# A hybrid encoder layer on eight cores: order of ScalarE's work and PSUM banks in the last stage, delays in the first head, and a mask product of half the columns

**Profiler page.** How to read it: one execution, slowest core, us unless ns; L and a number is a source line. 1 busy time by engine, 2 the same in 40 slices (tenths; PEclk the granted TensorE clock), 3 DMA queues, 4 the chain that set the end, 5 groups by cost and what they waited for, 6 DMA issues and landing times.

```text
span 2118.9 us, 57065 instructions; the slowest of 8 cores (2104.5 to 2118.9 us)
## 1 busy us (share of the span) xinstructions
PE 1982.2 (94%) x16482; PEld 1250.2 (59%) x16768; DVE 1255.7 (59%) x3514; ACT 1150.1 (54%) x2435; POOL 905.5 (43%) x1561
## 2 busy tenths in 40 slices
PE   2778899999999999999999999999999999999987
PEld 1455666766766766776776776775444444444443
DVE  2676667657657658658657666755425244255465
ACT  2567766776776776785786776775510110101243
POOL 3765566557556557547547556642100000000010
PEclk7899999999999999999999999999999999999999
DMA  9964254244345426316326425523270311211011
GB/s 193 203 158 131 69 109 114 75 97 107 87 80 124 97 51 152 74 57 136 92 73 130 94 67 134 135 65 102 41 121 11 61 33 28 46 26 21 11 80 80
DMA packets 127950, 188.63 MB, mean 89 GB/s; under 512 B 13088, under 2 KB 84000, under 8 KB 127136
## 3 DMA queue, kind: packets, MB, share of 16 engines
q0 software_dynamic: 35872, 73.54, 21.2%
q1 hardware_dynamic: 91776, 111.43, 17.5%
HBM read 226.21 MB, written 32.24 MB: 122 GB/s over the span
## 4 chain that ended last, share of the span: by engine, by line
PE 82%; DVE 5%; issue 5%; ACT 3%; DMA 3%; POOL 1%; DVEq 0%; ACTq 0%; another core or an unknown queue 0%; POOLq 0%; SPq 0%
PE psum L743 15%; PE psum L649 12%; PE psum L596 11%; PE psum L479 9%; PE psum L470 9%; PE psum L461 8%; PE psum L758 6%; PE psum L518 2%; DMA xt<-x_own 2%; DVE x L1331 1%; DMA W<-w_in 1%; PE psum L787 1%; ACT PT L904 1%; DVE tz L1355 1%; ACT tz L1009 1%
## 5 line engine op out<-in xcount | busy, mean ns | idle before, releaser
L904 ACT ACTIVATE PT<-psum 128x512 bf16<-128x512 f32 x1152 | 685.0, 602 | 366.6 <-PE psum L596 255.4
L649 PE MATMUL psum<-Vx,PT 128*128 128x129 bf16 x4352 | 419.6, 220 | 33.6 <-ACT PT L904 15.6
L649 PEld LDWEIGHTS psum<-Vx,PT 128*128 128x128 bf16 x4352 | 324.5, 98 | 174.8 <-issue 39.2
L596 PE MATMUL psum<-QTz,KT 128*128 128x256 bf16 x2176 | 415.1, 272 | 5.9 <-ACT PT L904 2.5
L743 PE MATMUL psum<-mixT,Wgu 128*128 128x512 bf16 (+1 forms) x1728 | 324.8, 346 | 3.3 <-issue 1.3
L470 PE MATMUL psum<-W,hTo 128*128 128x512 bf16 x960 | 310.8, 383 | 15.9 <-DMA W<-w_in 9.0
L479 PE MATMUL psum<-W,hTo 128*128 128x512 bf16 x1000 | 311.3, 383 | 2.5
L461 PE MATMUL psum<-W,hTt 128*128 128x448 bf16 x1024 | 296.5, 355 | 0.0
L994 ACT ACTIVATE sg<-psum 128x512 bf16<-128x512 f32 (+1 forms) x110 | 58.6, 533 | 401.6 <-PE psum L743 399.7
L743 PEld LDWEIGHTS psum<-mixT,Wgu 128*128 128x128 bf16 x1760 | 158.0, 98 | 170.0 <-issue 3.1
L596 PEld LDWEIGHTS psum<-QTz,KT 128*128 128x128 bf16 x2176 | 186.4, 97 | 108.4 <-issue 23.3
(11 more groups left out here) (184 smaller groups left out, 3333.7 us busy)
## 6 DMA issues: line engine op xcount, KB each, us to landing
hTt<-hT_scr SPq DMA_DIRECT2D x112, 256.0 KB, 3.9
cs<-c_cs SPq DMA_DIRECT2D x136, 144.0 KB, 3.6
W<-w_in POOLq DMA_DIRECT2D x32, 512.0 KB, 15.1
KcT<-ckT POOLq DMA_DIRECT2D x32, 512.0 KB, 7.2
Vc<-cv POOLq DMA_DIRECT2D x32, 512.0 KB, 10.0
Wgu<-w_gu POOLq DMA_DIRECT2D x22, 512.0 KB, 5.2
xt<-x_own SPq DMA_DIRECT2D x17, 512.0 KB, 6.6
v_own<-zc SPq DMA_DIRECT2D x136, 64.0 KB, 1.9
```

Of the source, the lines that this page charges most:

```text
L596: ins = pe.matmul(ps[:, c * 256:(c + 1) * 256], lhsT=KT[:, place, c, :], rhs=QTz[st.n % 2][:, :, :].rearrange("p m q -> p (m q)"), start=T ...
L649: ins = pe.matmul(po[:, m * 129:(m + 1) * 129], lhsT=p_[:, c * 256 + m * 128:c * 256 + (m + 1) * 128], rhs=V[:, place, c, 0:129], start=(u ...
L904: ins = act.activation(out=p_[:, :], in_=ps, func=AF.Exp, scale=0.125)
```

**Old kernel.**

| what | value |
|---|---|
| time, median of 3 runs | 2119.75 us |
| time of the profiled execution | 2120.52 us |
| span of its slowest core (core 6) | 2118.9 us |
| spans of the eight cores | 2104.5 to 2118.9 us |
| TensorE busy | 1982.2 us (94%) |
| VectorE, ScalarE, GpSimd busy | 1255.7 (59%), 1150.1 (54%), 905.5 us (43%) |
| chain that ended last | PE 82%, DVE 5%, issue 5%, ACT 3%, DMA 3% |

**Computes.**

```python
def diff_attn_prompt(qa, ka, va, lam):      # keys in chunks of 64, queries in blocks of 128
    ...
        s = jnp.einsum('bqhcd,bkhcd->bhcqk', q_blk, ka).astype(jnp.float32) * scale
        q_chunk = (bi * Q_BLOCK + jnp.arange(Q_BLOCK)) // CHUNK
        mask = k_chunk[None, :] <= q_chunk[:, None]
        p = jax.nn.softmax(jnp.where(mask, s, -jnp.inf), axis=-1)
        a = p[:, :, 0] - lam * p[:, :, 1]
        return jnp.einsum('bhqk,bkhe->bqhe', a.astype(va.dtype), va)

def merge_and_tail(x, o_a, o_r, gate_a, gate_r, p, w_o, g_ffn, w_ff_gate, w_ff_up,
                   w_ff_down, g_ple, w_ple, w_ple_gate):
    mix = jax.nn.sigmoid(gate_a) * o_a + jax.nn.sigmoid(gate_r) * o_r
    x = x + mix @ w_o
    h = rmsnorm(x, g_ffn)
    x = x + (jax.nn.silu(h @ w_ff_gate) * (h @ w_ff_up)) @ w_ff_down
    gate = jax.nn.sigmoid(rmsnorm(x, g_ple) @ w_ple_gate)
    return x + gate * (p @ w_ple)
```

**Change tried.** Four edits. In the last stage the turns use banks 6 and 7 in alternation, and a turn waits for the copy that last read the same bank; ScalarE copies turned rows before it makes the squares of the newer tile. In the slots up to 17 a weighted sum is placed at least 2500 ns (of the model clock) behind its scores in TensorE's list, where it was 1300; the rule that it comes at the latest three units behind stays. The squares of the rows of `x` are placed later among ScalarE's exponentials. The product that hides the later 64 keys from the earlier 64 queries of a diagonal block writes only the 2 x 64 columns of the earlier queries, where it wrote all 2 x 128.

```diff
+LAG_ROWS = 2500.0
...
     def turn_bank(which, p):
         if which:
-            return 6
+            return 6 + p % 2
         return 2 if p <= 10 else (7 if p <= 13 else 6 + p % 2)
...
         def turn_rows(which, p):
             for v in hbc_done.due("pe", which, p): pe.wait_ge(hbc_done.h, v)
             b = turn_bank(which, p)
-            if p >= 1:
-                for v in h_copied.due("pe", which, p - 1): pe.wait_ge(h_copied.h, v)
+            back = [q for q in range(p) if turn_bank(which, q) == b]
+            if back:
+                for v in h_copied.due("pe", which, back[-1]): pe.wait_ge(h_copied.h, v)
...
                 for c in range(2):
-                    ins = pe.matmul(ps[:, c * 256:(c + 1) * 256], lhsT=KT[:, place, c, :], rhs=QTz[st.n % 2][:, :, :].rearrange("p m q -> p (m q)"), start=True, stop=(c == 0 or u > 0))
+                    ins = pe.matmul(ps[:, c * 256:(c + 1) * 256], lhsT=KT[:, place, c, :], rhs=QTz[st.n % 2][:, :, :].rearrange("p m q -> p (m q)"), start=True, stop=True)
                 if u == 0:
-                    ins = pe.matmul(ps[:, 256:512], lhsT=hide[:, :], rhs=bass.AP(early, 0, [[128, 128], [0, 2], [1, 128]]), start=False, stop=True)
+                    ins = pe.matmul(ps[:, 256:512].rearrange("p (m q) -> p m q", m=2)[:, :, 0:64], lhsT=hide[:, :], rhs=bass.AP(early, 0, [[128, 128], [0, 2], [1, 64]]), start=False, stop=True, skip_group_check=True)
...
-                    while waiting and clock - waiting[0][1] >= LAG:
+                    while waiting and clock - waiting[0][1] >= (LAG_ROWS if n <= 17 else LAG):
                         weighted(waiting.popleft()[0])
                         clock += 228
...
             if 2 * n + 4 < NX:
-                todo.append((0.0, "rows of x"))
+                todo.append((0.3, "rows of x"))
...
         for p in range(NOWN + 3):
+            if 2 <= p < NOWN + 2:
+                rows_back(1, p - 2)
             if p < NOWN:
                 row_squares(1, p)
-            if 2 <= p < NOWN + 2:
-                rows_back(1, p - 2)
             if p >= 3:
                 q = p - 3
                 for v in z_sum.due("act", q): act.wait_ge(z_sum.h, v)
```

**Predicted.** It took the last stage to be bound by a loop of ScalarE and VectorE, heads after the first by TensorE, the first head by waits; 12.5 + 6 + 3 = 21.5 us off 2119.75 gave 2098 us, range 2089 to 2107.

**After the run.** Run time went down by 1.6%.

The changed kernel takes 2085.65 us (median of 4 runs, 2084.07 to 2087.05), beside 2118.97 us for the kernel before (median of 4, 2117.19 to 2120.87). The ratio is 0.9841, with a 95% interval of 0.9829 to 0.9854: about 33 us, or 1.6%, faster. Executions in which one half of the chip was slowed by a lower granted clock are left out of every comparison in this text.

The account below looks back on a forecast made before the run.

Parts of the forecast that it names:

- the largest term: Last stage: the copy leaves the loop of ScalarE and VectorE, 6.25 us per tile for 7.11 on 15 tiles, 12.5 us saved.
- the term of the first head: First head: of 14.6 us of TensorE's waits for exponentials most turns into other waits, 3 us counted as saved.
- The two banks: Last stage: with two banks for turns the next turn doesn't wait for the copies; no separate size given.
- The mask product: Heads after the first, TensorE-bound: 128 columns fewer, 53 ns on each of some 112 products, 6 us saved.
- The waits for VectorE: First head: delayed sums hold the shared bank longer, losing over 22 us, about 2122 us; chance of slower by over 0.2%: 0.02.

**Why the prediction was right in its direction and too small in its sum.**

The prediction took 12.5 us off for the last stage, 6 for the mask product and 3 for the first head, which gave 2098 us; the kernel took 2085.65. The direction and the largest term were right; the term of the first head was far too small, and one gain was left out.

**The main cause.** The largest part of the 33 us is ScalarE's order in the last stage. With that edit alone the kernel took 2103.34 us beside 2119.02, ratio 0.9934 (0.9916 to 0.9951), and the last stage fell from 111.2 to 98.3 us, as in the whole change. Before, each tile of 128 rows went round a loop of two engines: VectorE's addition, squares, copy and tanh on ScalarE, two operations on VectorE, the next addition, 7.11 us in all. The copy of the turned rows (1.00 us) needed nothing of the squares but stood behind them in ScalarE's list. Moved ahead, it runs in time in which ScalarE waited, and the loop is 6.20 us. Of the rest, 10.6 us came in the first head, 5.6 us in heads 1 to 7 (5.0 of them with the mask product alone), and 2 us in the transition from attention to the feed-forward network.

**The last stage: right, slightly small.** The prediction had the copy leave the loop, and took 6.25 us per tile in place of 7.11 on 15 tiles as 12.5 us (the product is 12.9). The period is 6.20 us. The stage and the way to its first tanh gave 12.9 + 1.0 = 13.9 us. Part of it is the clock: on five of the eight cores before, the stage took 111.8 us and on the others 110.1 to 110.2. Core 2, one of the five, shows from 2085 to 2090 us a granted clock of 0.66, where at full clock it is 1.00, and sixteen products took 5.30 us there for 3.61 (timeline, then the window: us, busy us of PE, PEld, DVE, ACT and POOL, granted clock, DMA share, GB/s):

```profile
2085.32 0.61 PE L501 MATMUL psum<-ident,hbc 128*128 128x128 bf16 x8 [1.72 <-ACT h3T L922]
2086.23 5.30 PE L787 MATMUL psum<-Wpg,h3T 128*128 128x512 bf16 x16 [0.31 <-ACT tz L1009]
...
2085.00:2090.00 5.00, 4.37 (x18) 1.86 (x19) 3.57 (x3) 2.04 (x3) 0.35 (x1) 0.66 0.06 22
```

Those 1.7 us are the difference between the cores. After the change the stage takes the same on all cores within 0.1 us. The same idle time of 1.72 us stands on cores 0, 3 and 5, whose sixteen products behind it took 3.61 us, so these traces don't show what decides whether the clock falls. The Trainium skill, "TensorE: Matmul & The Clock Gate", section "What's actually happening", says that the array's clock is set by how busy the engine has recently been, with a level of 1.2 and one of 2.4 GHz. The trace agrees in so far as 0.66 lies between half and full clock and the fall came where TensorE had been idle again and again (0.43, 0.31 and 1.72 us).

**The two banks: the reason given was wrong for this stage.** The prediction had the second bank keep the next turn from waiting. With ScalarE's order changed alone, and all turns in one bank, no turn waited for a copy, and the stage was as short; with the banks changed alone the 0.42 us ahead of the turn only moved to the product behind it, and the stage kept its 7.11 us per tile. What the edit does give, 3 us in the transition when made alone and about 2 within the whole change, was left out of the sum: its new rule also covers the turns for the feed-forward network, where one turn before had stood 2.70 us for a copy out of another bank. The diff showed this, and the prediction read the edit only where it was meant for. The 1 us that is missing within the whole change is the clock again: after the whole change the transition took 117.9 and 118.1 us on two cores, and 119.1 to 119.6 on the other six, where the granted clock fell for a moment (0.91 over 1440 to 1460 us on core 2, 1.00 on core 4).

**The mask product: right, slightly large.** Forecast were 53 ns on each of 112 diagonal blocks of heads 1 to 7, 6 us. With this edit alone heads 1 to 7 took 5.0 us less, 45 ns a block, and 5.6 us less in the whole change; with the lag alone they took 0.7 us less, which makes up the rest. The same page of the Trainium skill, section "Back-to-back issue gap", gives N/2.4 + 2.5 ns as the gap behind an isolated product of N columns at full clock, so that 128 columns fewer are an estimated 53 ns. The trace agrees: the mean duration fell from 273 to 220 ns, and the median from the start of the mask product to the next start from 109 to 56 ns; a little less of it shows in the time. For products that each load weights of their own the section gives other gaps, 81 ns at 128 columns and 131 at 512. Here the products of 512 columns in the last stage, each with its own weight load, follow each other at about 215 ns (16 in 3.61 us, the last of which takes 0.38), and the measurement decides.

**The first head: the step that failed.** The prediction said that of the 14.6 us that TensorE waited for exponentials on its slowest core most would turn into other waits, and counted 3 us. The first head became 10.6 us shorter between the two profiled executions, 9.5 against the mean of the three kernels that left it alone. With the later weighted sums (the lag of 2500 for 1300 ns) and the later squares of `x`, and nothing else changed, it was 215.3 us for 225.2, and the kernel 11 us faster (ratio 0.9947, 0.9921 to 0.9973). Means over the eight cores between 60 and 235 us say what turned into what: with these two edits the waits for exponentials fell from 11.2 to 5.0 us, those for VectorE's read of the sums from 14.7 to 12.1, those for the gates' read-out from 2.6 to nothing; the waits for the copies of turned `x` rose from 1.4 to 5.7 us and those for GpSimd's `vrs` by 1.3. So 11.4 us went and 5.6 came back, about half, where the prediction had 3 of 14.6 us left as gain and so four fifths come back, and TensorE worked 5.9 us more in the same window. Two things had been overlooked. The waits for VectorE, which the prediction feared would grow with later sums in the one shared bank, shrank. And the later squares, for which nothing was counted, add 2.2 us of work to that window once the lag is there, though 0.1 alone (one execution each; by the mean spans of the cores over all executions compared 4.1 and 1.8 us): with the lag alone the waits for the gates rose to 5.1 us, since squares that waited for a load of `x` stood ahead of the gates in ScalarE's list, and putting them behind removed that wait.

**What stays open.** The first head shrank by some 3 us more than TensorE's listed waits in that window did. The start of the head, which differs by a few us from core to core with the loads, and the mask product (about 1 us) may hold the rest; no run parted them. The single edits add up to 36 us by the mean spans of the cores (9.9 for lag and squares, 6.3 for the mask product, 14.8 for ScalarE's order, 4.7 for the banks), and the whole change has 33 by the same measure; the spread of one execution is 1 us. Of these 3 us the traces account for some 2: with the banks alone 0.8 us was the clock in the last stage, which the order also sets right, and after the whole change the clock takes 1 us in the transition. These are single executions, so this part stays an estimate.

**What to carry to other kernels.**

In a stage where no engine is full, write out the loop that closes on itself, operation by operation, and look on each engine for one in it that doesn't depend on the one before it: its place in the list is the whole cost, and a second buffer doesn't help while it stays there. When a wait at the head of an in-order list is taken away, look for what becomes the head next: an edit that does little alone can be worth more behind another (here 1.8 us alone and 4.1 behind the first, by mean spans whose difference has a standard error of 0.9). And read every caller of a changed helper, also those that the change isn't about.

**What the runs showed of the hardware.**

TensorE's granted clock fell to 0.66 over a stretch of 5 us in the last stage (2085 to 2090 us, core 2 before), where the engine's idle times were no longer than 1.72 us; it cost 1.7 us, and it came on five of eight cores, while three with the same idle times kept their clock. A product that writes 2 x 64 columns with gaps of 64 between them lasts 220 ns in the records, like one of 128 columns in one piece (219 to 220 ns), and the next product starts 56 ns after it in the median: the gaps cost nothing that the trace shows.
